# Second mixer: the latent attention's preparation placed within the second run of gates, the gating products in interleaved halves, the latent branch last

## The edit

- The gating products are issued within the first tile of `gate2b`, half of them ahead of its third pair of tiles and half ahead of its sixth. Within each, the matmuls of the two groups (output partitions 0 to 63 and 64 to 127) take turns.
- The latent queries, rotations, keys and values are issued within tiles 2 to 11 of `gate2b`, in the banks of `aux`. ScalarE's copies follow the gate of the same tile; the table of angles (Sin) and the masks are made after the first two gates.
- `gate2b` is unrolled on TensorE (`body=16`), as it already was on ScalarE.
- Queries, keys and the attention's working tiles get other places in `arena`, and the masks of this attention another place in a shared buffer.
- Branch 1 comes ahead of branch 0, in the stream of weights, on TensorE and on VectorE.

```diff
-    ("br2_0", 8, 0, 2), ("br2_1", 8, 0, 2), ("out2", 8, 1, 8),
+    ("br2_1", 8, 0, 2), ("br2_0", 8, 0, 2), ("out2", 8, 1, 8),
...
-        bCQ, bCKV, bKR, bU, bV, bCX, bCB, bCC, bP, bQ, bG, bOUT = 0, 2, 3, 4, 6, 8, 10, 12, 14, 16, 32, 48
+        bCQ, bCKV, bKR, bU, bV, bCX, bCB, bCC, bP, bG, bOUT = 0, 2, 3, 4, 6, 8, 10, 12, 14, 32, 48
+        bQH, bKH = bU, bCC
...
-        mla_units = [Unit(arena[0:QKD, bQ + h, qb * P:(qb + 1) * P], arena[0:QKD, bQ + 4 + h, 0:(qb + 1) * P],
+        mla_units = [Unit(arena[0:QKD, bQH + h, qb * P:(qb + 1) * P], arena[0:QKD, bKH + h, 0:(qb + 1) * P],
...
-        MLA = Attention(mla_units, lambda n: arena[:, 10 + n % 2, :], lambda n: arena[:, 12 + n % 2, :],
+        MLA = Attention(mla_units, lambda n: arena[:, 16 + n % 2, :], lambda n: arena[:, 18 + n % 2, :],
...
             for b in (2, 3):
                 branch(b)
-            pe.wait_ge(sgw_ready, 1)
-            pe.wait_ge(sgt_ready, 2)
-            for g in range(4):
-                rows = slice((g % 2) * 64, (g % 2) * 64 + 64)
-                nc.tensor.matmul(aux[rows, g // 2, :].rearrange("p (n t) -> p n t", n=4), ones[0:1, 0:64],
-                                 SGB[:, g * P:(g + 1) * P].unsqueeze(1).broadcast_to((1, 4, P)), start=True, stop=False,
-                                 skip_group_check=True)
+            def gating(i):
+                if i == 0:
+                    pe.wait_ge(sgw_ready, 1)
+                    pe.wait_ge(sgt_ready, 2)
+                for h in range(2):
+                    nc.tensor.matmul(aux[half(h), i, :].rearrange("p (n t) -> p n t", n=4), ones[0:1, 0:64],
+                                     SGB[:, (2 * i + h) * P:(2 * i + h + 1) * P].unsqueeze(1).broadcast_to((1, 4, P)),
+                                     start=True, stop=False, skip_group_check=True)
                 for n in range(4):
-                    last = nc.tensor.matmul(aux[rows, g // 2, n * P:(n + 1) * P],
-                                            arena[:, bOUT + g // 2, n * P + (g % 2) * 64:n * P + (g % 2) * 64 + 64],
-                                            SGW[:, g * P:(g + 1) * P], start=False, stop=(n == 3), skip_group_check=True)
-                if g % 2:
-                    last.then_inc(sg_psum, 1)
-            split_pe(pe, "gate2b", tiles_of(bH), tiles_of(bH, DT))
-            for b in range(BANKS):
-                pe.wait_ge(drained[b], (STAGE["br2_0"].tile0 - b + BANKS - 1) // BANKS)
-
-            pe.wait_ge(lat_ready, 3)
-            pe.wait_ge(sgt_ready, 2)
-            pe.wait_ge(sg_out, 2)
-            for h in range(MLA_H):
+                    for h in range(2):
+                        last = nc.tensor.matmul(aux[half(h), i, n * P:(n + 1) * P],
+                                                arena[:, bOUT + i, n * P + h * 64:n * P + h * 64 + 64],
+                                                SGW[:, (2 * i + h) * P:(2 * i + h + 1) * P], start=False, stop=(n == 3),
+                                                skip_group_check=True)
+                last.then_inc(sg_psum, 1)
+
+            def latent_query(h):
+                if h == 0:
+                    pe.wait_ge(lat_ready, 3)
+                if h == 1:
+                    pe.wait_ge(pool_out, 2)
+                if h == 3:
+                    pe.wait_ge(mq_ready, 1)
                 for k in range(2):
-                    last = nc.tensor.matmul(gp[0:QKD, h, :], UQ[:, k, h * QKD:(h + 1) * QKD], arena[:, bCQ + k, :],
+                    last = nc.tensor.matmul(aux[0:QKD, 1 + h % 3, :], UQ[:, k, h * QKD:(h + 1) * QKD], arena[:, bCQ + k, :],
                                             start=(k == 0), stop=(k == 1))
                 last.then_inc(mq_psum, 1)
-            pe.wait_ge(stat_ready, n_pe.sums)
-            nc.tensor.matmul(aux[0:QKD, 0, :], const("perm_mla")[0:QKD], arena[0:QKD, bKR, :], start=True,
-                             stop=True).then_inc(mrot, 1)
-            for h in range(MLA_H):
-                pe.wait_ge(mq_ready, h + 1)
-                pe.wait_ge(mroped, h + 1)
-                nc.tensor.matmul(aux[0:QKD, 0, :], const("perm_mla")[0:QKD], arena[0:QKD, bQ + h, :], start=True,
-                                 stop=True).then_inc(mrot, 1)
-                nc.tensor.matmul(gp[0:NOPE, h, :], WK[:, h * NOPE:(h + 1) * NOPE], arena[:, bCKV, :], start=True,
-                                 stop=True).then_inc(mk_psum, 1)
-            pe.wait_ge(pool_out, 2)
-            for tk in range(4):
-                last = nc.tensor.matmul(aux[:, 2 + tk // 2, (tk % 2) * 256:(tk % 2) * 256 + 256],
-                                        arena[:, bCKV, tk * P:(tk + 1) * P], WV, start=True, stop=True)
-            last.then_inc(mv_psum, 1)
-            pe.wait_ge(mk_ready, MLA_H)
+
+            def turn_rope(n):
+                if n == 0:
+                    pe.wait_ge(stat_ready, n_pe.sums)
+                    pe.wait_ge(sg_out, 2)
+                else:
+                    pe.wait_ge(mq_ready, n)
+                    pe.wait_ge(mroped, n)
+                nc.tensor.matmul(aux[0:QKD, 0, :], const("perm_mla")[0:QKD], arena[0:QKD, bQH + n - 1 if n else bKR, :],
+                                 start=True, stop=True).then_inc(mrot, 1)
+
+            def latent_key(h):
+                pe.wait_ge(mq_ready, min(h + 2, MLA_H))
+                if h == 3:
+                    pe.wait_ge(mk_ready, 1)
+                nc.tensor.matmul(aux[0:NOPE, 1 + (h + 1) % 3, :], WK[:, h * NOPE:(h + 1) * NOPE], arena[:, bCKV, :],
+                                 start=True, stop=True).then_inc(mk_psum, 1)
+
+            def latent_values():
+                pe.wait_ge(mk_ready, MLA_H)
+                for tk in range(4):
+                    last = nc.tensor.matmul(aux[:, 2 + tk // 2, (tk % 2) * 256:(tk % 2) * 256 + 256],
+                                            arena[:, bCKV, tk * P:(tk + 1) * P], WV, start=True, stop=True)
+                last.then_inc(mv_psum, 1)
+
+            def beside_gates(j, k):
+                if j == 0 and k in (2, 5):
+                    gating(k // 4)
+                if k != 2:
+                    return
+                if j == 2:
+                    turn_rope(0)
+                if j == 3:
+                    latent_query(0)
+                    latent_query(1)
+                if j == 4:
+                    latent_query(2)
+                if j == 5:
+                    latent_query(3)
+                if 6 <= j <= 9:
+                    turn_rope(j - 5)
+                    latent_key(j - 6)
+                if j == 11:
+                    latent_values()
+
+            split_pe(pe, "gate2b", tiles_of(bH), tiles_of(bH, DT), body=16, between=beside_gates)
+            for b in range(BANKS):
+                pe.wait_ge(drained[b], (STAGE["br2_1"].tile0 - b + BANKS - 1) // BANKS)
             pe.wait_ge(mv_ready, 1)
             pe.wait_ge(mroped, MLA_H + 1)
             attention_pe(pe, MLA)
 
-            for b in (0, 1):
+            for b in (1, 0):
                 branch(b)
             pe.wait_ge(merged, 4 * DT)
...
-            def gates(name, first, free):
+            def latent_copies(j):
+                if j == 0:
+                    act.wait_ge(trig, 1)
+                    for x in (SIN, COS):
+                        nc.scalar.activation(x[RP], x[RP], ACT.Sin).then_inc(trig_done, 1)
+                if j == 1:
+                    round_masks_act(a, mask2)
+                for h in {3: (0, 1), 4: (2,), 5: (3,)}.get(j, ()):
+                    act.wait_ge(mq_psum, h + 1)
+                    nc.scalar.activation(arena[0:QKD, bQH + h, :], aux[0:QKD, 1 + h % 3, :], ACT.Copy).then_inc(mq_ready, 1)
+                if 6 <= j <= 9:
+                    h = j - 6
+                    if h == 0:
+                        act.wait_ge(mroped, 1)
+                    a.go(nc.scalar.activation(arena[RP, bKH + h, :], arena[RP, bKR, :], ACT.Copy))
+                    act.wait_ge(mk_psum, h + 1)
+                    nc.scalar.activation(arena[0:NOPE, bKH + h, :], aux[0:NOPE, 1 + (h + 1) % 3, :],
+                                         ACT.Copy).then_inc(mk_ready, 1)
+                if j == 11:
+                    act.wait_ge(mv_psum, 1)
+                    nc.scalar.activation(VM, aux[:, 2:4, :].rearrange("p a (c n) -> p (a c) n", c=2),
+                                         ACT.Copy).then_inc(mv_ready, 1)
+
+            def gates(name, first, free, beside=None):
 
                 for t in loop_tiles(act, STAGE[name], a, body=16):
                     split_ahead_act(act, t)
...
                     a.go(nc.scalar.activation(arena[:, bG + t.j, :], gp[:, t.bank, :], ACT.Sigmoid,
                                               bias=pcol("gate_b2", first + t.j)))
                     a.tell(drained[t.bank])
+                    if beside:
+                        beside(t.j)
 
             gates("gate2a", 2 * DT, False)
             for i in range(2):
...
```

(27 more changed lines are left out.)

## The computation

```python
def second_block(x, ...):
        h = rmsnorm(x, norm_mix_pre[l])
        (c_q, c_kv, k_r, sg_u, sg_v, cv_x, cv_b, cv_c, pool_in, gate_pre) = split_cols(h @ w_in[l])
        gates = jax.nn.sigmoid(gate_pre + gate_b[l]).reshape(B_, S_, N_BRANCH, D_)
        y_a = mla(c_q, c_kv, k_r, positions, ...) @ w_br_mla[l]
        y_b = spatial_gating(sg_u, sg_v, ...) @ w_br_sg[l]
        y_c = short_conv(cv_x, cv_b, cv_c, conv_w[l]) @ w_br_conv[l]
        y_d = multiscale_pool(pool_in, ...) @ w_br_pool[l]
        merged = (gates[:, :, 0] * y_a + gates[:, :, 1] * y_b
                  + gates[:, :, 2] * y_c + gates[:, :, 3] * y_d)
        x = x + rmsnorm(merged @ w_out[l], norm_mix_post[l])
...
def mla(c_q, c_kv, k_rope, positions, q_norm, w_uq, kv_norm, w_ukv):
    q = (rmsnorm(c_q, q_norm) @ w_uq)            # 4 heads of 64 + 32 (rotated)
    kv = (rmsnorm(c_kv, kv_norm) @ w_ukv)        # 4 heads: 64 of keys, 64 of values
    ... rope(q_rope), rope(k_rope), causal softmax attention
def spatial_gating(u, v, ...):
    s = einsum('gts,bnsgc->bntgc', w, vc) + b_s  # 4 groups, 4 chunks of 128 tokens
    return gelu(u) * s
```

## The kernel as it stood

| what | us |
|---|---|
| median of the timed runs (3328.88 to 3331.40) | 3331.13 |
| the profiled execution, its own time | 3344.26 |
| its span in the trace | 3342.5 |
| TensorE busy | 3185.3 (95%) |
| VectorE / ScalarE / GpSimd busy | 1574.2 / 1110.0 / 1172.6 |
| mean granted TensorE clock | 0.972 |
| share of TensorE in the chain of work that ended last | 75%, of it line 388: 53% of the span |

### Profiler output for the unedited kernel

How to read it: one execution, slowest core, us unless ns; L and a number is a source line. 1 busy time by engine, 2 the same in 40 slices (tenths; PEclk the granted TensorE clock), 3 DMA queues, 4 the chain that set the end, 5 groups by cost and what they waited for, 6 DMA issues and landing times.

```text
span 3342.5 us, 62930 instructions
## 1 busy us (share of the span) xinstructions
PE 3185.3 (95%) x25706; PEld 2418.5 (72%) x25706; DVE 1574.2 (47%) x2344; ACT 1110.0 (33%) x1562; POOL 1172.6 (35%) x603
## 2 busy tenths in 40 slices
PE   7999999979899999999999998989999899999999
PEld 5757888848688886777767866458887774448887
DVE  6755553185155555677331421445152567635060
ACT  5413343212433333443234313232222333522121
POOL 3333444414143421444434422014443255014443
PEclk9999999979899999999999999999999889999999
DMA  3212333313000001555423322113332122023333
GB/s 131 82 44 79 98 94 101 107 50 95 26 3 3 3 3 64 177 183 181 141 81 108 95 70 69 45 58 100 95 96 87 57 64 71 1 63 100 95 95 101
DMA packets 74611, 268.62 MB, mean 80 GB/s; under 512 B 8719, under 2 KB 8730, under 8 KB 74240
## 3 DMA queue, kind: packets, MB, share of 16 engines
q1 hardware_dynamic: 73536, 262.53, 24.7%
q0 software_dynamic: 896, 3.52, 0.3%
HBM read 261.71 MB, written 2.10 MB: 79 GB/s over the span
## 4 chain that ended last, share of the span: by engine, by line
PE 75%; issue 10%; DVE 7%; POOL 4%; ACT 3%; DMA 0%; POOLq 0%; DVEq 0%; SPq 0%; ACTq 0%
PE gp L388 53%; POOL w_low L357 4%; PE gp L1227 4%; PE gp L2194 2%; PE gp L314 2%; PE gp L2727 2%; PE aux L1357 1%; PE aux L1227 1%; PE gp L1999 1%; PE gp L2679 1%; PE aux L2008 1%; DVE arena L1679 1%; DVE aux L2894 1%; PE aux L1222 1%; PE aux L2627 1%
## 5 line engine op out<-in xcount | busy, mean ns | idle before, releaser
L357 POOL TENSOR_TENSOR w_low<-ring,w_high 128x1024 fp32r<-128x1024 f32 x397 | 956.0, 2409 | 1817.1 <-ACT w_high L326 1817.1
L326 ACT ACTIVATE w_high<-ring 128x1024 fp32r<-128x1024 f32 x397 | 420.1, 1059 | 1338.7 <-PE gp L388 1283.8
L388 PE MATMUL gp<-ffn_h,w_high 128*128 128x512 f32 x2432 | 757.7, 393 | 12.7 <-DVE ffn_h L418 5.1
L388 PEld LDWEIGHTS gp<-ffn_h,w_high 128*128 128x128 f32 x2432 | 455.1, 189 | 123.3 <-POOL w_low L357 12.6
L388 PE MATMUL gp<-ffn_h,w_low 128*128 128x512 f32 x1216 | 474.9, 391 | 0.0
L388 PE MATMUL gp<-ffn_high,w_high 128*128 128x512 f32 x928 | 362.2, 390 | 3.0 <-POOL w_low L357 2.9
L388 PE MATMUL gp<-ffn_low,w_high 128*128 128x512 f32 x864 | 336.8, 390 | 0.0
L388 PE MATMUL gp<-ffn_high,w_low 128*128 128x512 f32 x864 | 336.7, 390 | 0.0
L388 PEld LDWEIGHTS gp<-ffn_h,w_low 128*128 128x128 f32 x1216 | 229.2, 189 | 48.3
L2116 DVE TENSOR_TENSOR arena<-arena 128x512 f32<-128x512 f32 x64 | 152.5, 2383 | 200.7 <-ACTq L163 200.7
L388 PE MATMUL gp<-in_h,w_high 128*128 128x512 f32 x768 | 242.0, 397 | 4.4 <-DVE in_h L416 4.2
(11 more groups left out here) (475 smaller groups left out, 5068.9 us busy)
## 6 DMA issues: line engine op xcount, KB each, us to landing
ring<-in_weights SPq DMA_DIRECT2D x437, 512.0 KB, 3.5
H<-in_ada SPq DMA_DIRECT2D x48, 512.0 KB, 4.2
arena<-arena SPq DMA_DIRECT2D x32, 67.5 KB, 2.0
X<-in_x SPq DMA_DIRECT2D x4, 512.0 KB, 7.2
out_x<-X SPq DMA_DIRECT2D x8, 256.0 KB, 3.0
arena<-in_sm POOLq DMA_DIRECT2D x1, 1024.0 KB, 5.0
cst<-in_cst SPq DMA_DIRECT2D x1, 756.0 KB, 9.5
arena<-in_hy_f_w POOLq DMA_DIRECT2D x1, 512.0 KB, 5.2
```

The source lines that it names most:

```text
L326: nc.scalar.activation(w_high[:, slab % PARTS, :], ring[:, slab % RING, :], ACT.Copy).then_inc(high_ready, 1)
L357: nc.gpsimd.tensor_tensor(w_low[:, slab % PARTS, :], ring[:, slab % RING, :], w_high[:, slab % PARTS, :], ALU.subtract).then_inc(low_ready, 1)
L388: last = nc.tensor.matmul(gp[:, t.bank, :], wt[:, slab % PARTS, w], x(k), start=(k == 0 and q == 0), stop=(k == sum(kt) - 1 and q == 2))
```

## Measured

Run time stayed within half a per cent, down by 0.27%.

| | before | changed |
|---|---|---|
| median of 12 executions each, us | 3331.27 | 3325.32 |
| lowest and highest, us | 3326.38, 3341.55 | 3316.37, 3331.66 |
| the profiled execution, its own time, us | 3344.26 | 3319.47 |
| its span, us | 3342.5 | 3317.7 |
| mean granted clock of that execution | 0.972 | 0.978 |

The ratio is 0.9973, with a 95% interval from 0.9961 to 0.9985: 6.0 us less, where 17.5 were forecast. The two traces by themselves say 24.8 us less. Both are only one execution each, and the executions of the kernel before that were timed in this study lie up to 21 us apart. So two questions have to be kept apart: what the change does where it acts, and what reaches the end on average.

What follows compares the result with a forecast made beforehand. TensorE was taken to bound the stretch, waiting for VectorE and ScalarE in the latent preparation; 4.3 + 1.8 + 3.7 + 8.0 - 1.5 + 1.2 = 17.5 us saved gave a forecast of 3314 us, from 3308 to 3321.

Steps and rivals of the forecast that it cites:

- Gating at full clock, minus 4.3: Gating products ahead of gate2b: 12.30 us at mean clock 0.63 should take 8.0 between dense matmuls, minus 4.3 us.
- the start of the second gates at full clock, minus 1.8: Gate2b began at the low clock (0.98 over 90.30 us); holding the clock should save about 1.8 us.
- Products on disjoint column halves run in pairs, minus 3.7: Gating products: if disjoint column halves pair as the pooling products did, 8.0 us becomes about 4.3, minus 3.7.
- The waits of the latent preparation hidden in the gates, minus 8.0: Between gate2b's last matmuls and the first scores, 26.3 us: some 17 of matmuls and about 1.2 stay, minus 8.0 us.
- 1.5 for insertions: Cost charged for some fourteen insertions of the moved matmuls: 1.5 us.
- 1.2 of idle time ahead of the first branch after the attention: Branch 1 need not wait for the copy of the attention's output: minus the 1.18 us idle ahead of branch 0.
- The 17.5 us of the sum: Whole gain forecast for the kernel: 4.3 + 1.8 + 3.7 + 8.0 - 1.5 + 1.2 = 17.5 us.
- The rival: Mixed small products hold gate2b at 1.2 GHz some 50 us, costing about 25 us, ending near 3339; slower given 0.03.

## Looking back

### Why the prediction was wrong

The kernel became 6.0 us faster (3331.27 to 3325.32, ratio 0.9973, interval 0.9961 to 0.9985); forecast were 3314 us and a range from 3308 to 3321. The direction was right, and so was nearly every term for the stretch of the mixer (from the first matmul of branch 2 to the first of `out2`); what failed was the last step, that a stretch 17.5 us shorter makes the program 17.5 us shorter, together with the time from which it was taken off.

**The main cause of the outcome.** The change cuts 18.9 us out of its own stretch (217.8 and 218.1 us in two traces before, 199.0 in three after). On average some 7 us of that are lost again in stages that it does not touch: all timed executions together have a mean of 3337.0 us before (107) and 3325.4 after (36), 11.6 less. Putting the time back showed that the loss comes from when the later stages run. With 18.9 us of unused full matmuls in front of the attention, so that all later stages stood where they had stood, the mean rose by 13.0 us only (to 3338.4, standard error 1.6). With 1.8 us of them it did not rise but fell, to 3320.1, and with 3.4 us it was 3327.0. What the later stages cost thus depends on when they come, not only on how much work they have.

The means is TensorE's clock: with 18.9 and 1.8 us put in, the mean granted clock of the timed executions was 0.9770 and 0.9774 against 0.9754, and at an equal clock of 0.975 the 18.9 us cost 17.4. The traces show how it can differ: behind a thin spell of the third mixer the clock fell to 1.2 GHz for 17.2 us in one execution of the kernel before and for 3.5 us in another, and with 3.4 us of matmuls put in, 30.8 us of its attention ran at half clock where with 1.8 us it did not. From the feed-forward of the second block to the output products of the third mixer the program took 706.1 to 718.8 us in eleven traces, with the same instructions. The Trainium skill, "TensorE: Matmul & The Clock Gate", section "What's actually happening", says that the gate watches activity in a free-running window, and that the same kernel therefore starts with a different number of matmuls at the low clock from run to run. The traces show such differences within a kernel too: the same work, 17.2 or 3.5 us at half clock.

**The second part of the miss is the time that the gain was taken off.** The 17.5 us were taken off 3331.13 us, the median of three executions, and so the forecast was 3314. The 107 executions of the kernel before have a mean of 3337.0, 5.9 more. The forecast of 3313.6, with 5.9 for this and 7.3 for what was lost again, less 1.4 because the stretch gave 18.9 instead of 17.5, makes 3325.4, the mean that was measured. The 6.0 us of the result hold such an accident too: its 12 executions of the kernel before have a mean of 3332.8, those of later sets 3337.2 to 3338.1.

Step by step:

- **Gating at full clock, minus 4.3, and the start of the second gates at full clock, minus 1.8: right.** The prediction expected that the gating products, at 0.63 of full clock where they stood in a row for 12 us, would run at full clock among dense matmuls. With gating alone put back ahead of the gates the clock fell again (0.62 over 12.0 us); within the gates it stayed at full, even with the halves one after the other.
- **Products on disjoint column halves run in pairs, minus 3.7: right.** Gating takes 4.06 us within the gates; one group after the other it takes 8.06, and the stretch was 4.0 us longer so. Together with the clock, moving gating alone shortened the stretch by 10.3 us, against 9.8 in the sum.
- **The waits of the latent preparation hidden in the gates, minus 8.0, less 1.5 for insertions, and minus 1.2 of idle time ahead of the first branch after the attention: 7.7 in the sum, 8.8 measured**, as what is left of the gain with gating put back. The two were not measured apart. The insertions, in eleven places, cost some 0.6 us instead of 1.5: eight query products lengthened the stream of gates by 6.9 us, as long as they took in a row before. TensorE was busy 110.10 of 110.10 us, so neither ScalarE's copies nor the rotations beside GpSimd's splits held back a slab.
- **The 17.5 us of the sum, taken off the median of three executions as the gain of the whole: wrong.** The stretch gave 18.9; 11.6 reached the mean of all executions and 6.0 the median of the result. The step took the time in all other stages as fixed.
- **The rival** had the clock fall within the second gates and cost 25 us. It didn't: the clock was 1.00 over the whole stretch in all three traces of the changed kernel. It was right to look to the clock, wrong on the place.
- **The range** (13 us wide) allowed for misses in the terms only, and not for that of the kernel before: the mean of 12 executions of the kernel before was 3332.8 us once and 3338.1 another time.

**What stays open.** Where the average execution of the changed kernel loses its 7 us was not seen: each trace is one execution, and the three of the changed kernel were short ones (3319.47, 3320.63 and 3316.51 us). The stages from the feed-forward to the third mixer's output are the likeliest place, since they are the only ones behind the change whose time differed by more than 0.1 us among the eleven traces, but that is argued. It is open too how often the fall in the gating products comes in the untraced executions of the kernel before. It came in both traces; if it were often missing, the average stretch of before would be shorter than 218 us and the loss elsewhere smaller. That 18.9 us of added matmuls cost 5.9 us less than their own time doesn't hang on this, as the traces with and without them both have the gating at full clock. Why a shift by 17.1 us (with 1.8 us put in) loses nothing and shifts by 18.9 and 15.5 us (with none and with 3.4) do was not worked out.

### What to carry to other kernels

It can pay to put small products, with few rows or columns, between dense ones: here that kept TensorE at full clock and was worth 10 us of the stretch, 6 by the clock and 4 by products on disjoint column halves taking turns. A local gain read from two traces is sure only for the stretch. Where stages behind it have thin spells, time them over many executions, and add a small dummy shift as a control before a gain or loss of a few us is put down to the change itself. The mean granted clock beside each time (about 3 us for each 0.001 here) tells quickly whether such falls are at work. And a forecast is best taken off a mean of many executions: three of them lay 5.9 us below that of 107.

### What the runs showed of the hardware

- TensorE fell to half clock while it was busy all the time: 12.30 of 12.30 us in the gating products, at a mean of 0.63. Being busy with small products was not enough there; among full matmuls the same products ran at 1.00.
- Products on output partitions 0 to 63 and 64 to 127, issued in turns, ran side by side with 128 input rows: 16 records in 1.09 us, where 8 took 1.09. Issued one group after the other within the same gates they did not overlap: 4.03 us for half of the gating instead of 2.03.
- 83 more matmuls cost 13.0 us of 18.9, and 8 more cost nothing that could be seen (3320.1 us against 3324.4 on the same chip, standard error of the difference 2.6).
- Full matmuls with small products put among them in eleven places lost little to the change between the two kinds: nothing that shows at the query products (6.9 us, and 6.92 in a row), 0.23 us at each half of the gating (2.26 instead of 2.03).
